# Gates of six column tiles in the mix by Strassen's scheme: 7 products of half blocks for two tiles

**Trace summary.** The page is one execution under the profiler, slowest core; times in us unless marked ns, Lnnn a source line. Parts: engine busy times, 40 slices in busy tenths (PEclk is TensorE's granted clock), DMA queues, the critical chain, the costliest instruction groups (busy, mean ns, idle before and its releaser), DMA issues.

```text
span 1164.8 us, 17950 instructions
## 1 busy us (share of the span) xinstructions
PE 1137.5 (98%) x7217; PEld 1015.6 (87%) x7217; DVE 616.6 (53%) x958; ACT 450.8 (39%) x857; POOL 145.6 (12%) x101
## 2 busy tenths in 40 slices
PE   8999998999998999999999999999999999999997
PEld 8999986676668888899999988998899899889975
DVE  3765447332376455543343236446696278348647
ACT  4453455314464454632122133231365136315620
POOL 3233214121441122210000001000000000000000
PEclk9999999999999999999999999999999999999999
DMA  6223232007262332232212261123122322322132
GB/s 229 73 74 111 80 102 22 19 1 217 69 229 89 109 100 78 87 118 82 81 54 81 87 220 37 37 72 124 58 73 73 109 73 73 108 73 74 55 127 91
DMA packets 53515, 106.78 MB, mean 92 GB/s; under 512 B 10910, under 2 KB 31942, under 8 KB 52294
## 3 DMA queue, kind: packets, MB, share of 16 engines
q1 hardware_dynamic: 53446, 105.81, 28.0%
HBM read 99.32 MB, written 7.40 MB: 92 GB/s over the span
## 4 chain that ended last, share of the span: by engine, by line
PE 80%; DVE 3%; ACT 1%; issue 1%; DMA 0%; DVEq 0%
PE psum L740 26%; PE psum L1184 24%; PE psum L1303 13%; PE psum L878 3%; PE psum L857 3%; PE psum L836 2%; PE psum L1084 1%; PE psum L1101 1%; PE psum L860 1%; PE psum L1063 1%; PE psum L1047 1%; PE psum L884 1%; PE psum L1108 1%; DMA work<-memT 0%; DVE arena L1520 0%
## 5 line engine op out<-in xcount | busy, mean ns | idle before, releaser
L1603 DVE TENSOR_TENSOR w_low<-raw,w_high 128x1024 fp32r<-128x1024 f32 (+2 forms) x56 | 75.9, 1356 | 94.3 <-ACT w_high L2175 93.9
L2175 ACT CAST w_high<-raw 128x1024 fp32r<-128x1024 f32 (+2 forms) x56 | 64.7, 1156 | 128.7 <-PE psum L1184 103.8
L1184 PE MATMUL psum<-w_high,hid_low 128*128 128x512 f32 x280 | 109.0, 389 | 0.0
L1184 PE MATMUL psum<-w_high,hid_high 128*128 128x512 f32 x280 | 109.0, 389 | 0.0
L1184 PE MATMUL psum<-w_low,hid_high 128*128 128x512 f32 x280 | 108.9, 389 | 0.0
L740 PE MATMUL psum<-x_high,w_high 128*128 128x320 f32 x368 | 86.8, 310 | 1.4 <-DVE w_low L1603 1.4
L740 PE MATMUL psum<-x_high,w_low 128*128 128x320 f32 x368 | 86.5, 309 | 0.0
L740 PE MATMUL psum<-x_low,w_high 128*128 128x320 f32 x368 | 86.5, 309 | 0.0
L740 PE MATMUL psum<-xa_high,wa_high 128*128 128x320 f32 x320 | 74.8, 315 | 2.2 <-DVE xa_low L1379 2.2
L740 PE MATMUL psum<-xa_high,wa_low 128*128 128x320 f32 x320 | 73.5, 311 | 0.0
L740 PE MATMUL psum<-xa_low,wa_high 128*128 128x320 f32 x320 | 73.3, 311 | 0.0
(11 more groups left out here) (379 smaller groups left out, 2700.3 us busy)
## 6 DMA issues: line engine op xcount, KB each, us to landing
raw<-w_tiles SPq DMA_DIRECT2D x60, 512.0 KB, 3.5
raw<-w_mix SPq DMA_DIRECT2D x15, 768.0 KB, 4.3
ring<-w_h SPq DMA_DIRECT2D x18, 512.0 KB, 3.6
ring<-w_piece SPq DMA_DIRECT2D x24, 256.0 KB, 2.7
pair_raw<-w_tiles SPq DMA_DIRECT2D x12, 512.0 KB, 4.4
work<-cmkT SPq DMA_DIRECT2D x8, 512.0 KB, 4.1
work<-cmv SPq DMA_DIRECT2D x8, 512.0 KB, 5.4
mem_w<-w_mem SPq DMA_DIRECT2D x11, 256.0 KB, 2.7
```

The source lines that it names most:

```text
L1184: mm = pe.matmul(column_quads(ps[bank][:, :]), act[part][:, k, tok(t)], column_quads(weights[weight])[:, :, kk * P:(kk + 1) * P], start=st ...
L1603: dve.tensor_tensor(w_low[slot][:, 0:width], raw[slot][:, 0:width], w_high[slot][:, 0:width], ALU.subtract).then_inc(sem("low_out"), 1)
L2175: act.copy(w_high[slot][:, 0:width], raw[slot][:, 0:width]).then_inc(sem("high_out"), 1)
```

**Timings so far.**

- time, median of 3 (lowest to highest): 1163.86 us (1163.76 to 1166.18)
- profiled execution, its own time: 1166.63 us
- its span in the profile: 1164.8 us
- PE busy: 1137.5 us (98%)
- PEld (weight loads) busy: 1015.6 us (87%)
- DVE busy: 616.6 us (53%)
- ACT busy: 450.8 us (39%)
- POOL busy: 145.6 us (12%)
- granted TensorE clock: 0.996 of full speed
- DMA: 106.78 MB, mean 92 GB/s

**Computes.**

```python
h = x @ w_in                       # q|k|v of three branches, and gate_pre (3 x 1024 columns)
branches = (gated_deltanet(h), window_attention(h), memory_attention(h))   # 512 wide each
gates = split(sigmoid(gate_pre), 3)
merged = gates[0] * (branches[0] @ w_branch[0])
for i in range(1, 3):
    merged = merged + gates[i] * (branches[i] @ w_branch[i])
x = layer_norm(alpha * x + merged @ w_o)
y = layer_norm(alpha * x + square(relu(x @ w_up)) @ w_down)
```

**Patch.** Tile 0 and 1 stay four jobs as before. Tiles 2 to 7 are handled as six units of two tiles and one branch. A unit multiplies the gate's weights, cut into 2 x 2 blocks of 512 words of k by 128 columns, with the tokens, cut into 2 x 2 blocks of k by 320 tokens, in seven products of 12 matmuls each (Strassen's scheme in Winograd's form), followed by two branch products of 24 matmuls, one for each tile. Sums of weight blocks (S1 to S4) are made on VectorE for each unit, sums of token blocks once, on GpSimd and VectorE. The products are added to the four blocks of the gate by VectorE, and ScalarE takes the sigmoid of the blocks in place. The products use banks 0 to 3, the branch products banks 4 to 7. The merged sum of a tile is kept in `first_sum` and split into parts, two tiles at a time, at the end of the mix. Gate and branch weights arrive in transfers of their own.

```diff
 
 
 PAIRS = 4
-PRODUCTS = tuple((_p, _n) for _p in range(PAIRS) for _n in (1, 2, 6, 7, 5, 3, 4))
+ORDER = (1, 2, 6, 7, 5, 3, 4)
+PRODUCTS = tuple((_p, _n) for _p in range(PAIRS) for _n in ORDER)
 FACTOR_OF = {1: "A11", 2: "A12", 3: "S4", 4: "A22", 5: "S1", 6: "S2", 7: "S3"}
 LAST_USE = {"A11": 1, "A12": 2, "S23": 7, "S1": 5, "S4": 3, "A22": 4}
-FACTORS = tuple((_x, _p) for _p in range(PAIRS) for _x in ("A11", "A12", "S23", "S1", "S4", "A22"))
+FACTORS = ("A11", "A12", "S23", "S1", "S4", "A22")
 SUMS, BLOCKS = ("S1", "S3", "S2", "S4"), ("C11", "P1+P6", "P1+P6+P7", "P5", "C12", "C21")
 READER = {2: "C11", 3: "C12", 4: "C21", 5: "P5", 6: "P1+P6", 7: "P1+P6+P7"}
 
 
+GATE_UNITS = tuple((2 + 2 * _p, _b) for _p in range(3) for _b in range(2))
+NUNIT = len(GATE_UNITS)
+SUM_ORDER = (0, 2, 1, 3)
+def pair_index(c, p):
+    return p if c == 0 else NUNIT + PAIRS * (c - 1) + p
 def product_count(c, p, n):
-    return len(PRODUCTS) * (c - 1) + PRODUCTS.index((p, n)) + 1
+    return len(ORDER) * pair_index(c, p) + ORDER.index(n) + 1
 
 
 def factor_count(c, name, p):
-    return NPRE + 2 + len(FACTORS) * (c - 1) + FACTORS.index(("S23" if name in ("S2", "S3") else name, p)) + 1
+    return NPRE + 2 + len(FACTORS) * pair_index(c, p) + FACTORS.index("S23" if name in ("S2", "S3") else name) + 1
 
 
...
             stream_in(0, 0, w_mix[0][:, 0:4 * P], first=True)
             sp.wait_ge(sem("pv_mm"), NU)
             stream_in(1, 1, w_mix[1], first=True)
-            with sp.Fori(1, JOBS // 2) as i:
+            def gate_load(u):
+                tile, b = GATE_UNITS[u]
+                if u:
+                    sp.wait_ge(sem("wa_low"), factor_count(0, "A22", u - 1))
                 for s in range(2):
-                    stream_in(2 * i + s, s, wtile(w_mix, 2 * i + s))
+                    load(gate_raw[s], w_mix[2 * (tile + s) + b][:, 4 * P:], "pair_in")
+            def branch_load(u):
+                tile, b = GATE_UNITS[u]
+                if u:
+                    sp.wait_ge(sem("piece_low"), PIECES + 2 * u)
+                else:
+                    sp.wait_ge(sem("low_out"), 3)
+                for s in range(2):
+                    load(branch_raw[s], w_mix[2 * (tile + s) + b][:, 0:4 * P], f"piece{s}_in")
+            gate_load(0)
+            for n in range(2, JOBS):
+                stream_in(n, n % 2, w_mix[n])
+            branch_load(0)
+            for u in range(1, NUNIT):
+                gate_load(u)
+                branch_load(u)
...
+            def gate_product(u, n):
+                name, at = FACTOR_OF[n], ORDER.index(n)
+                pe.wait_ge(sem("wa_low"), factor_count(0, name, u))
+                if at >= 4:
+                    old = ORDER[at - 4]
+                    if old == 1:
+                        pe.wait_ge(sem("kept_out"), kept_count(0, u))
+                    else:
+                        pe.wait_ge(sem("block_out"), block_count(0, u, READER[old]))
+                elif u:
+                    pe.wait_ge(sem("block_out"), block_count(0, u - 1, FREES[at]))
+                elif at < 2:
+                    pe.wait_ge(sem("gated_out"), JOBS - 1)
+                else:
+                    pe.wait_ge(sem("sg_out"), JOBS - 1)
+                summed = {4: 3, 5: 0, 6: 1, 7: 2}.get(n)
+                if u == 0 and summed is not None:
+                    pe.wait_ge(sem("xo_out"), 13 + SUM_ORDER.index(summed) + 1)
+                tokens = gate_sum[summed] if summed is not None else tuple(quarter(x, {1: 0, 2: 2, 3: 3}[n]) for x in xp)
+                b = ps[at % 4][:, 0:HALF]
+                for k in range(4):
+                    for i, (weight, part) in enumerate(((0, 0), (0, 1), (1, 0))):
+                        mm = pe.matmul(b, gate_factor[name][weight][:, k], tokens[part][:, k],
+                                       start=k == 0 and i == 0, stop=k == 3 and i == 2)
+                mm.then_inc(sem("product_mm"), 1)
+            def branch_product(u, j):
+                tile, br = GATE_UNITS[u]
+                pe.wait_ge(sem("piece_low"), PIECES + 2 * u + j + 1)
+                if u:
+                    pe.wait_ge(sem("gated_out"), JOBS + 2 * (u - 1) + j + 1)
+                elif j == 0:
+                    pe.wait_ge(sem("sg_out"), JOBS)
+                else:
+                    pe.wait_ge(sem("gated_out"), JOBS)
+                for k in range(4):
+                    for i, (weight, part) in enumerate(((0, 0), (0, 1), (1, 0))):
+                        for half in range(2):
+                            mm = pe.matmul(ps[6 - 2 * j + half][:, 0:HALF], branch_parts[j][weight][:, k],
+                                           op[1 + br][part][:, k, half * HALF:(half + 1) * HALF],
+                                           start=k == 0 and i == 0, stop=k == 3 and i == 2)
+                mm.then_inc(sem("piece_mm"), 1)
+            for n in range(JOBS):
+                mix_job(n)
+            for u in range(NUNIT):
+                for n in ORDER:
+                    gate_product(u, n)
+                for j in range(2):
+                    branch_product(u, j)
 
...
+            def gated_product(x, gate, branch, done, add, total):
+                for h in range(2):
+                    c = slice(h * HALF, (h + 1) * HALF)
+                    last = dve.scalar_tensor_tensor(gated[x][:, c], ps[branch + h][:, 0:HALF], 1.0 / ALPHA,
+                                                    gate[:, c], ALU.mult, ALU.mult)
+                last.then_inc(sem("gated_out"), 1)
+                dve.wait_ge(sem("gated_out"), done)
+                if add:
+                    dve.wait_ge(sem("merged_two"), total + 1)
+                    dve.tensor_tensor(cols(first_sum, total), cols(first_sum, total), gated[x], ALU.add
+                                      ).then_inc(sem("merged_out"), 1)
+                else:
+                    dve.scalar_tensor_tensor(cols(first_sum, total), cols(first_sum, total), 0.5 / ALPHA, gated[x],
+                                             ALU.mult, ALU.add).then_inc(sem("merged_two"), 1)
...
+            def gate_sums(u):
+                dve.wait_ge(sem("pair_in"), 32 * (u + 1))
+                (a11, a12), (a21, a22) = ((r[:, 0:512], r[:, 512:DM]) for r in gate_raw)
+                s = sum_raw
+                if u:
+                    dve.wait_ge(sem("wa_low"), factor_count(0, "A22", u - 1))
+                else:
+                    dve.wait_ge(sem("low_out"), JOBS)
+                    dve.wait_ge(sem("tile_mm"), JOBS - 1)
+                dve.tensor_tensor(s["S1"], a21, a22, ALU.add).then_inc(sem("sum_out"), 1)
+                dve.tensor_tensor(s["S3"], a11, a21, ALU.subtract).then_inc(sem("sum_out"), 1)
+                dve.wait_ge(sem("sum_out"), sum_count(0, u, "S1"))
+                dve.tensor_tensor(s["S2"], s["S1"], a11, ALU.subtract).then_inc(sem("sum_out"), 1)
+                dve.wait_ge(sem("sum_out"), sum_count(0, u, "S2"))
+                dve.tensor_tensor(s["S4"], a12, s["S2"], ALU.subtract).then_inc(sem("sum_out"), 1)
...
+            def gate_add(u, name):
+                c = gate_block
+                out, n, other = {"C11": (c[:, 0], 2, gate_kept), "P1+P6": (c[:, 1], 6, gate_kept),
+                                 "P1+P6+P7": (c[:, 2], 7, c[:, 1]), "P5": (c[:, 1::2], 5, c[:, 1:3]),
+                                 "C12": (c[:, 1], 3, c[:, 1]), "C21": (c[:, 2], 4, c[:, 2])}[name]
+                dve.wait_ge(sem("product_mm"), product_count(0, u, n))
+                if name == "C11":
+                    dve.wait_ge(sem("kept_out"), kept_count(0, u))
+                    dve.wait_ge(sem("gated_out"), JOBS + 2 * u)
+                if name in ("P1+P6+P7", "P5", "C12", "C21"):
+                    earlier = {"P1+P6+P7": "P1+P6", "P5": "P1+P6+P7"}.get(name, "P5")
+                    dve.wait_ge(sem("block_out"), block_count(0, u, earlier))
+                b = ps[ORDER.index(n) % 4][:, 0:HALF]
+                if name == "P5":
+                    b = b.unsqueeze(1).to_broadcast([P, 2, HALF])
+                dve.tensor_tensor(out, b, other, ALU.add).then_inc(sem("block_out"), 1)
+            def merged_low(i):
                 dve.wait_ge(sem("mh_out"), i + 1)
-                dve.tensor_tensor(cols(mp_flat[1], i), total, cols(mp_flat[0], i), ALU.subtract
-                                  ).then_inc(sem("merged_parts"), 2)
-
...
+            def gate_unit(u):
+                following = u + 1 < NUNIT
+                if following:
+                    gate_sums(u + 1)
+                gate_add(u, "C11")
+                gate_add(u, "P1+P6")
+                if following:
+                    gate_low(u + 1, "A11")
+                    gate_low(u + 1, "A12")
+                gate_add(u, "P1+P6+P7")
+                if following:
+                    gate_low(u + 1, "S23")
+                gate_add(u, "P5")
+                if following:
+                    gate_low(u + 1, "S1")
+                gate_add(u, "C12")
```

(245 more changed lines are left out.)

31 lines of the change are left out of this document (15 added, 16 removed).

**Predicted.** The prediction took TensorE to bound the mix: 72 fewer matmuls at 146.7 ns take 10.6 us off, and waits give back up to 1 us. It forecast 1153.6 us, between 1152.0 and 1157.5.

**Effect.** Run time stayed within half a per cent, up by 0.25%.

The changed kernel takes 1168.8 us (median of 14 runs, 1166.11 to 1170.0) against 1166.14 us (14 runs, 1163.6 to 1168.72) of the kernel before on the same chips: a ratio of 1.0025, with a 95% interval of 1.0015 to 1.0034. The profiled execution's span is 1167.6 us, where it was 1164.8.

A forecast was written before the change was run, and what follows sets the result against it.

The forecast's parts named there:

- saving 12 matmuls in each of six units: In the mix's gate products: 96 matmuls a unit become 84, 72 fewer in all at 146.7 ns, 10.6 us saved.
- VectorE has room: In each two-tile unit: VectorE's sums, low parts, block additions and gated products take about 15 us of 19.4 us.
- its way to the other side: In the units: VectorE takes next unit's sums before bank-freeing additions; TensorE stalls 2 us or more in each of six; 1166 us.
- the start-up passes of GpSimd, 23 us, fit inside the 42 us of four jobs: Before the first unit: GpSimd's eight passes over 1280 words, estimated at 23 us, fit the remaining four jobs' 42 us.
- 1 us allowed for all waits: At the first unit's start and the mix's end: waits for factors and merged parts together cost up to 1 us.
- The cost of a VectorE pass beside GpSimd: VectorE in units: sums and low parts of 512 words about 0.69 us, one low part 1.23, block additions 0.48 and 0.82.
- the prediction's price of a wait: TensorE waits in the mix: up to 1 us together, or 2 us or more per unit in the slower case.

**Why the prediction was wrong.**

**Main cause.** The time rose by 2.7 us (1166.1 to 1168.8) where 10.6 were to be saved. The saved matmuls were real, and two gaps of TensorE, each followed by a stretch at half clock, gave back more than they saved. In the changed kernel TensorE stands 5.0 us before the last of the four single jobs and 3.8 us in the first unit, and the clock behind them costs 1.6 and 2.6 us. By starts of matmuls the gaps are 5.2 and 4.0 us (5.50 - 0.29 and 4.11 - 0.15), 13.4 us with the clock; less 10.6 us saved, that is 2.8 us, as the mix's length shows (169.1 to 171.8 us). With two orders of instructions changed and nothing else, ScalarE's sigmoid and weight cast of the next job ahead of the four token casts, and VectorE's two block additions of unit 0 ahead of the next unit's sums, the kernel took 1155.6 us (4 runs), 0.9908 of the kernel before, against 1.0025 of the change as made, and the mix 159.8 us.

**The step that saving 12 matmuls in each of six units is worth 72 x 146.7 ns = 10.6 us: right.** With both orders changed the mix is 9.2 us shorter than in the kernel before, two waits of 0.6 and 0.3 us are left in it, and the clock is full from 530 to 570 us. The time that the 10.6 us were taken from was low, though: 1163.9 us, the median of 3 runs, where 14 runs have 1166.1. From that the same sum gives 1155.6 us. This accounts for 2.3 us of a miss of 15.2.

**The step that VectorE has room, about 15 us of work in a unit of 19.4 us: right for five units of six, and no proof for the first.** From 570 to 655 us it is busy 65.7 of 85 us, which is 15.0 us in 19.4, and TensorE has no gap. But busy time says nothing of the order. In unit 0, the first, VectorE was idle for 5.04 us, waiting for the next unit's weights, with two additions behind that wait which TensorE needed. The prediction named this mechanism as its way to the other side, at 2 us or more in each of six units and 1166 us together; it struck in one unit, for 3.8 us and 2.6 us of clock. With the additions first in that unit alone the kernel took 1162.9 us, ratio 0.9972, and this gap was gone. In the changed kernel units 2 to 5 don't meet it, as their loads go out at the start of the 7 us of branch products of the unit before last (at 568.1 us for unit 2, whose sums are made from 576.4 on); the load for unit 1 goes out 4.6 us after the first product of unit 0, in which its sums are wanted at once. With both orders changed the same order of sums before additions in unit 1 still costs TensorE 0.3 us.

**The step that the start-up passes of GpSimd, 23 us, fit inside the 42 us of four jobs, with 1 us allowed for all waits: the allowance failed.** The eight passes took 29.2 us (6.34 + 9.11 + 13.70) instead of 23 and ended 39.6 us after the mix began, so they did fit. But the step compared sums of durations, and what it had allowed 1 us for, TensorE's waits with the clock behind them, measured 13.4 us. For the first gap the path was this. The chain from GpSimd's token additions through VectorE's sums to ScalarE's casts ran from 498.7 to 527.8 us, and ScalarE, which takes instructions in order, stood in it for 11.45 us with the second job's sigmoid and the last job's weights queued behind. With ScalarE's order alone changed the gap of 5.0 us was gone and the kernel took 1163.4 us, ratio 0.998; the mix was 4.2 us shorter than in the changed kernel, where 6 to 7 were expected, since the gap in unit 0 grew to 5.4 us.

**The cost of a VectorE pass beside GpSimd was mis-sized.** The prediction took VectorE's durations from stretches in which GpSimd did nothing. There a low part of 1536 words takes 1.75 us, a sum of 512 words 0.68 and an addition of 640 words 0.82. Beside GpSimd's passes over 1280 words they took 4.43, up to 3.45, and 1.55 to 3.4 us. With GpSimd held back until the weights of the last job were ready, the gap before that job was 1.6 us instead of 5.0, but three of the four weight sums of unit 0 then took 3.4 us each and a wait of 4.2 us came before the first product: the mix stayed at 171.7 us (one run, 1167.0 us).

By the Trainium skill, "SBUF — State Buffer", section "Who interferes with whom", a VectorE instruction with two SBUF inputs contends with a GpSimd instruction that reads SBUF, and the ports that they share are an exclusive lock. The traces agree: with ScalarE's order changed a sum of 512 words (0.68 us alone) took 3.45 us beside GpSimd passes of 3.5 us (13.97 us for four), about as long as one of these. The gated products, with one input in PSUM, kept their 0.89 us for two.

**The clock was left out of the prediction's price of a wait.** Behind each of the six gaps of 3.7 to 5.4 us in the mixes of the changed kernel and its variants the granted clock was lower (0.50 and 0.51 in two stretches of 5 us behind gaps of 5.4 and 5.3 us), and it stayed 1.00 around the waits of 0.3 to 1.6 us. The Trainium skill, "TensorE: Matmul & The Clock Gate", section "What's actually happening", says that the clock has just these two levels, 1.2 GHz after idleness and 2.4 GHz when busy. The trace agrees for the lower level: behind a gap a matmul of 320 columns came every 0.27 us, which is 320 columns at 1.2 GHz; at the full level it is 0.147 us, somewhat over the 0.133 of 320 columns at 2.4 GHz. What the clock adds to a gap is not fixed, nor does it follow the gap's length: 1.6 us behind the one of 5.0, 2.6 behind the one of 3.8, and from 1.4 to 2.8 us behind the other four. With its clock the gap of 5.0 us cost 6.8 us and that of 3.8 us cost 6.6; why the stretches at half clock differ in length is not shown.

So the range of 1152.0 to 1157.5 us left 4.2 us above its own sum without waits (1163.9 - 10.6 = 1153.3 us), and a single one of the two gaps, with its clock, was more than that. Both lay at the seam between the old jobs and the new units.

**What to carry to other kernels.**

Where a pipeline changes form, follow each in-order engine through the seam instruction by instruction: an instruction that waits for a slow chain or a fresh transfer must not stand ahead of one that TensorE needs sooner, however low the engine's busy share. Price VectorE's passes with two SBUF operands by what they cost while GpSimd runs, and count for a TensorE gap of a few microseconds a half-clock stretch behind it as well, here 1.4 to 2.8 us. When a change removes work from a saturated engine and the time doesn't fall, list that engine's waits before doubting the count.

**What was not expected of the hardware.**

VectorE's addition to `first_sum` took 1.75 us in units 0 to 4 and 0.82 us in unit 5, with the same shape and operands; GpSimd's low parts of 1.3 us lie beside the long ones (those at 570.96 and 574.49 us beside the additions at 571.19 and 574.71), and none beside the short ones. It cost nothing there, as VectorE was off the path.

The slowing goes both ways. GpSimd's first two passes over 1280 words took 6.34 us, the next two 9.11 us, with VectorE's low part of 1536 words and the 2560-word low part of a branch beside them; the latter took 3.90 us against 2.83 us in the kernel before.
